# v's bias added by VectorE, v rows normalised by ScalarE two tiles behind, and three transfers and sums moved

## What was changed

- v's bias: the two SEL matmuls of each tile go; the bias row is broadcast into an SBUF tile VB (in the ring slot of panel N_U[1], which is then loaded after the last v tile), and VectorE adds it: PSUM + VB into VR. ScalarE's Gelu then works in place on VR.
- v rows: ScalarE writes the normalised rows (Identity with scale and bias), two tiles behind its Gelu; GpSimd makes the bias -mean*rstd in a third small operation.
- Mixing sums: the four small matmuls are issued before the last v tile, into banks 4 to 7; u and mix exchange banks; the first mix waits for both mixing biases.
- x block 2 is fetched when the last panel of w_ada has landed, no longer panel 3, and weight panels 6 and 7 are issued after block 2 has landed.
- The sum, root and scaling of blocks 2 and 3 sit one GLU unit later.
- xg stores 4 to 7 go out on SyncE's queue; 0 to 3 stay on ScalarE's.

```diff
-N1_SUM = {2: 8, 3: 12, 4: 16}
-N1_ROOT = {2: 9, 3: 13, 4: 17}
-N1_SCALE = {10: (2, 0, 3), 11: (2, 3, 6), 12: (2, 6, 8), 14: (3, 0, 4), 15: (3, 4, 8), 18: (4, 0, 3), ...
+N1_SUM = {2: 9, 3: 13, 4: 16}
+N1_ROOT = {2: 10, 3: 14, 4: 17}
+N1_SCALE = {11: (2, 0, 3), 12: (2, 3, 6), 13: (2, 6, 8), 15: (3, 0, 4), 16: (3, 4, 8), 18: (4, 0, 3), ...
-STAGE_AT = {25: 0, 26: 1, 27: 2, 28: 3, 33: 4, 34: 5, 39: 6}
+STAGE_AT = {25: 0, 26: 1, 27: 2, 28: 3}
+    VB = at("vb", [128, D], F32, WOFF + (N_U[1] % NRING) * 4096)
 # TensorE, v stage
         for i, tt in enumerate(V_ORDER):
+            if i == NTT - 1:
+                mix_sums()
             if i >= 2:
-                e.wait_ge(a_v, i - 1)
+                e.wait_ge(v_va, i - 1)
...
-                e.matmul(o_, lhsT=SEL, rhs=BR[:, h * 512:(h + 1) * 512], start=True, stop=False)
...
-        UB, MB = (4, 5, 0, 1), (6, 7, 2, 3)
+        UB, MB = (2, 3, 0, 1), (4, 5, 6, 7)
...
-            elif u >= 2:
+            elif u == 0:
                 e.wait_ge(v_bt, 2)
             if u == 0:
-                e.wait_ge(v_nb, NTT)
+                e.wait_ge(a_nb, NTT)
 # ScalarE, v stage
         for i in range(NTT):
-            e.wait_ge(pe_v, i + 1)
...
-            act(VR[i % 3], PS[i % 2], AF.Gelu_apprx_tanh).then_inc(a_v, 1)
+            e.wait_ge(v_va, i + 1)
+            act(VR[i % 3], VR[i % 3], AF.Gelu_apprx_tanh).then_inc(a_v, 1)
+            if i >= 2:
+                v_rows(i - 2)      # act(dst, vr, AF.Identity, bias=nmr[:, i:i + 1], scale=rstd[:, i:i + 1])
             if i in CONV_V:
                 conv_round(CONV_V[i])
 # VectorE, v stage
         for i in range(NTT):
-            e.wait_ge(a_v, i + 1)
-            row_stats(VR[i % 3], i % 2, mv[:, i % 2, :]).then_inc(v_mv, 1)
             if i >= 1:
-                v_rows(i - 1)
+                v_stats(i - 1)
+            if i == 0:
+                e.wait_ge(d_vb, 16)
+                e.wait_ge(pe_cs, 8)
+            elif i >= 3:
+                e.wait_ge(a_nb, i - 2)
+            e.wait_ge(pe_v, i + 1)
+            tt_(VR[i % 3], PS[i % 2], VB, ALU.add).then_inc(v_va, 1)
             if i in (8, 9, 11, 12):
                 v_output((8, 9, 11, 12).index(i))
             if i in CONV_V:
                 conv_round(CONV_V[i])
+        v_stats(NTT - 1)
         mix_bias(0)
-        v_rows(16)
         mix_bias(1)
 # GpSimd
-        for n in range(4, 8):
-            load(n)
+        load(4)
+        load(5)
+        e.wait_ge(d_xs[2][1], 16)
+        load(6)
+        load(7)
...
+            e.tensor_scalar(out=nmr[:, i:i + 1], in0=mv[:, i % 2, 0:1], scalar1=rstd[:, i:i + 1], scalar2=-1.0, op0=ALU.mult, op1=ALU.mult).then_inc(p_rsv, 1)
-            if i in (4, 6, 8, 10):
+            if i in (4, 8, 10):
...
+        e.wait_ge(v_va, NTT)
+        load(N_U[1])
 # SyncE
-        e.wait_ge(d_w[3], 16)
+        e.wait_ge(d_ada[KC - 1], 16)
         for b in range(2, NST):
...
         for j in range(0, KC, 2):
+            if j >= 4:
+                stage(j)
+                stage(j + 1)
             gf_store(j)
             gf_store(j + 1)
+            if j == 4:
+                e.wait_ge(pe_ga, glu_last(5) + 1)
+                e.dma_start(out=VB, in_=b_v.partition_broadcast(128)).then_inc(d_vb, 16)
```

More of the change, by code:

```diff
@@ L56 @@
 N1_SQUARE = {5: (2, 0, 4), 6: (2, 4, 8), 10: (3, 0, 8), 12: (4, 0, 4), 14: (4, 4, 8)}
-N1_SUM = {2: 8, 3: 12, 4: 16}
-N1_ROOT = {2: 9, 3: 13, 4: 17}
-N1_SCALE = {10: (2, 0, 3), 11: (2, 3, 6), 12: (2, 6, 8), 14: (3, 0, 4), 15: (3, 4, 8), 18: (4, 0, 3), 19: (4, 3, 6), 20: (4, 6, 8)}
+N1_SUM = {2: 9, 3: 13, 4: 16}
+N1_ROOT = {2: 10, 3: 14, 4: 17}
+N1_SCALE = {11: (2, 0, 3), 12: (2, 3, 6), 13: (2, 6, 8), 15: (3, 0, 4), 16: (3, 4, 8), 18: (4, 0, 3), 19: (4, 3, 6), 20: (4, 6, 8)}
 N1_SAMPLE = 21
@@ L152, in build @@
     vecs = din("vecs", [128, KC, NVEC])
-    rows = din("rows", [4, D])
+    rows = din("rows", [2, D])
+    b_v = din("b_v", [1, D])
     cache = din("cache", [16, 30, D])
@@ L197, in build @@
     rsc = at("rsc", [128, NTT], F32, o); o += 96
+    nmr = at("nmr", [128, NTT], F32, o); o += 96
     negh = at("negh", [128, NTT], F32, o); o += 96
@@ L248, in build @@
     CVS = [at(f"cvs{i}", [16, 8, 64], BF16, OFF_S + 12288 + i * 1024) for i in range(2)]
-    SEL = at("sel", [128, 128], BF16, OFF_S + 14336)
     CVT = at("cvt", [128, NTT, D], BF16, OFF_RC)
@@ L311, in build @@
     d_gf = [sem(f"d_gf{i}") for i in range(KC)]; d_cbb = sem("d_cbb"); d_csd = [sem("d_csd0"), sem("d_csd1")]; d_cvt = sem("d_cvt"); d_ncs = sem("d_ncs")
-    d_wsf = sem("d_wsf"); d_lvg = sem("d_lvg"); d_lvb = sem("d_lvb"); d_taps = sem("d_taps"); v_cvm = sem("v_cvm"); d_cv = sem("d_cv")
+    d_vb = sem("d_vb"); d_wsf = sem("d_wsf"); d_lvg = sem("d_lvg"); d_lvb = sem("d_lvb"); d_taps = sem("d_taps"); v_cvm = sem("v_cvm"); d_cv = sem("d_cv")
     d_xr = [sem(f"d_xr{i}") for i in range(NST)]
@@ L316, in build @@
     v_seq = sem("v_seq"); a_seq = sem("a_seq"); p_seq = sem("p_seq")
-    p_ident = sem("p_ident"); p_mask = sem("p_mask"); v_const = sem("v_const"); v_one = sem("v_one"); v_br = sem("v_br"); v_sel = sem("v_sel"); a_cT = sem("a_cT")
+    p_ident = sem("p_ident"); p_mask = sem("p_mask"); v_const = sem("v_const"); v_one = sem("v_one"); v_br = sem("v_br"); a_cT = sem("a_cT")
     pe_ad = sem("pe_ad"); v_ada = sem("v_ada")
@@ L326, in build @@
     v_tw = sem("v_tw"); a_tw = sem("a_tw"); pe_cp = sem("pe_cp"); pe_cs = sem("pe_cs"); v_cp = sem("v_cp"); v_cs = sem("v_cs")
-    p_ws = sem("p_ws"); pe_v = sem("pe_v"); a_v = sem("a_v"); v_mv = sem("v_mv"); p_rsv = sem("p_rsv"); v_nb = sem("v_nb"); v_cvo = sem("v_cvo")
+    p_ws = sem("p_ws"); pe_v = sem("pe_v"); v_va = sem("v_va"); a_v = sem("a_v"); v_mv = sem("v_mv"); p_vr = sem("p_vr"); p_rsv = sem("p_rsv"); a_nb = sem("a_nb"); v_cvo = sem("v_cvo")
     pe_bt = sem("pe_bt"); a_bsb = sem("a_bsb"); v_bt = sem("v_bt")
@@ L518, in pe_program, with mix_sums @@
         e.wait_ge(v_const, 1)
-        e.wait_ge(v_sel, 3)
-        e.wait_ge(v_br, 2)
+        e.wait_ge(v_br, 1)
+        def mix_sums():
+            e.wait_ge(p_ws, 3)
+            e.wait_ge(v_cp, 32)
+            e.wait_ge(v_cs, 16)
+            for kind in range(2):
+                mm(bank(4 + 2 * kind), onesb, (WT, WTS)[kind].rearrange("p g t -> p (g t)"), 0, 0)
+                mm(bank(5 + 2 * kind), onesb[32:34, :], BR[32:34, kind * 512:(kind + 1) * 512], 0, 0).then_inc(pe_bt, 1)
         for i, tt in enumerate(V_ORDER):
+            if i == NTT - 1:
+                mix_sums()
             if i >= 2:
-                e.wait_ge(a_v, i - 1)
+                e.wait_ge(v_va, i - 1)
             else:
@@ L533, in pe_program @@
                         e.wait_ge(d_w[n % NRING], d_w_at(n))
-                    ins = e.matmul(o_, lhsT=hT[:, k, tt * 128:(tt + 1) * 128], rhs=wide(n)[:, k % 4, :], start=False, stop=k == KC - 1)
+                    ins = mm(o_, hT[:, k, tt * 128:(tt + 1) * 128], wide(n)[:, k % 4, :], k, KC - 1)
             ins.then_inc(pe_v, 1)
@@ L574, in pe_program @@
                 e.wait_ge(a_ug, u - 3)
-            elif u >= 2:
-                e.wait_ge(v_bt, 1)
+            else:
+                e.wait_ge(v_va, NTT - 1 + u // 2)
             for k in range(KC):
@@ L579, in pe_program @@
             ins.then_inc(pe_u, 1)
-            if u == 0:
-                mix_sums()
             if u >= 2:
@@ L611, in pe_program @@
                 e.wait_ge(a_sg, U - 1)
-            elif U == 0:
-                e.wait_ge(a_ug, 37)
             else:
-                e.wait_ge(v_u, 37)
+                e.wait_ge(v_u, 37 + 2 * U)
             for k in range(KC):
@@ L622, in pe_program @@
                 e.wait_ge(v_ab, U - 1)
-            elif U == 0:
-                e.wait_ge(a_ug, 38)
             else:
-                e.wait_ge(v_u, 38)
+                e.wait_ge(v_u, 38 + 2 * U)
             if br == 0:
@@ L883, in act_program, with v_rows @@
                 conv_round(CONV_G[n])
-        stage(7)
-        for i in range(NTT):
-            e.wait_ge(pe_v, i + 1)
[L889 to L892, removed]
-            act(VR[i % 3], PS[i % 2], AF.Gelu_apprx_tanh).then_inc(a_v, 1)
+        def v_rows(i):
+            tt = V_ORDER[i]
+            vr = VR[i % 3]
+            dst = nB[:, tt, :, :].rearrange("p k t -> p (k t)")
+            e.wait_ge(p_rsv, i + 1)
+            if tt == 1:
+                for j in range(4, KC):
+                    e.wait_ge(d_gf[j], 16)
+            elif tt == 13:
+                e.wait_ge(d_xg[4], 16)
+                e.wait_ge(d_xg[5], 16)
+            elif tt == 15:
+                e.wait_ge(v_tw, 10)
+            elif tt == 8:
+                e.wait_ge(d_xg[6], 16)
+                e.wait_ge(d_xg[7], 16)
+            elif tt == 6:
+                e.wait_ge(v_tw, 16)
+            elif tt == 2:
+                e.wait_ge(d_cv, 32)
+            if tt >= 15:
+                act(CVO[tt - 15], vr, AF.Identity, bias=nmr[:, i:i + 1], scale=rstd[:, i:i + 1])
```

(61 more changed lines are left out.)

## The program it belongs to

```python
h = rmsnorm(x) * (1 + scale1) + shift1
proj = h @ w_in + b_in                       # u, v, GLU pair, gate logits
u, v = split(gelu(z)); v = layernorm(v, ln_v_g, ln_v_b)
a = (u * (tril(W_s[g]) @ v + b_s[g])) @ w_pa + b_pa          # chunks of 128 positions
glu = ga * sigmoid(gb)
bb = silu(layernorm(causal_depthwise_conv(glu, width 31))) @ w_pb + b_pb
x = x + gate1 * ((sigmoid(gA) * a + sigmoid(gB) * bb) @ w_o)
x = x + gate2 * swiglu_ffn(rmsnorm(x) * (1 + scale2) + shift2)
y = rmsnorm(x)
```

## Where the time went without the edit

| what | value |
|---|---|
| time, median of 3 | 1169.96 us (1169.6 to 1170.62) |
| profiled execution's own time | 1173.76 us |
| its span, slowest core (core 1) | 1172.7 us |
| spans of the other cores | 1160.4 to 1167.3 us |
| TensorE busy | 1135.1 us, 97% |
| VectorE, ScalarE, GpSimd busy | 536.5, 417.1, 223.2 us |
| TensorE's granted clock, mean of core 1 | 0.986 |
| matmuls that add v's bias | 34, from 198.6 to 280.6 us |
| TensorE's longest wait on acx | 3.65 us, ending at 80.60 us |
| TensorE's wait on cvt, core 1 only | 2.9 us |
| VectorE's 8 operations of one mixing bias | 2.15 us |
| chain of waits, share of TensorE | 87% |

### Profiler output for the unedited kernel

The page is one execution under the profiler, slowest core; times in us unless marked ns, Lnnn a source line. Parts: engine busy times, 40 slices in busy tenths (PEclk is TensorE's granted clock), DMA queues, the critical chain, the costliest instruction groups (busy, mean ns, idle before and its releaser), DMA issues.

```text
span 1172.7 us, 19945 instructions; the slowest of 8 cores (1160.4 to 1172.7 us)
## 1 busy us (share of the span) xinstructions
PE 1135.1 (97%) x7096; PEld 627.0 (53%) x7096; DVE 536.5 (46%) x1060; ACT 417.1 (36%) x686; POOL 223.2 (19%) x288
## 2 busy tenths in 40 slices
PE   4889999999999999999999999999999999999997
PEld 1434576555565555555554545555555555555456
DVE  2445655787874444343445744222233222222376
ACT  4348655442332555612125763111000111111333
POOL 2124100233662000011116600100000000000442
PEclk9889999999999999999999999999999999999999
DMA  9996286341321222455564033611232221111034
GB/s 215 163 253 119 88 183 149 67 92 48 73 37 19 37 37 36 105 140 95 101 139 125 1 73 52 101 25 25 43 54 48 42 37 25 26 26 25 1 144 162
DMA packets 44263, 94.77 MB, mean 81 GB/s; under 512 B 21476, under 2 KB 24804, under 8 KB 43240
## 3 DMA queue, kind: packets, MB, share of 16 engines
q0 software_dynamic: 14400, 51.39, 26.2%
q1 hardware_dynamic: 25064, 34.25, 9.5%
q10 hardware_dynamic: 4704, 7.87, 2.1%
HBM read 129.28 MB, written 17.04 MB: 125 GB/s over the span
## 4 chain that ended last, share of the span: by engine, by line
PE 87%; DMA 7%; DVE 2%; POOL 1%; issue 1%; ACT 1%; ACTq 0%; DVEq 0%; SPq 0%; POOLq 0%
PE ps L384 80%; PE ps L534 5%; DMA W<-wp 4%; DMA xs<-xt 1%; DMA csd<-cvs 1%; PE ps L381 1%; POOL acx L1454 1%; PE ps L529 1%; DVE x1b L1013 1%; DVE xm L1010 0%; POOL adaw L1457 0%; ACT L771 0%; ACT h L771 0%; ACT sqx L771 0%; DVE bt L1013 0%
## 5 line engine op out<-in xcount | busy, mean ns | idle before, releaser
L384 PE MATMUL ps<-hT,W 128*128 128x384 bf16 (+1 forms) x1600 | 324.5, 353 | 2.8 <-ACT hT L771 1.3
L384 PE MATMUL ps<-h,W 128*128 128x384 bf16 (+1 forms) x1760 | 325.0, 348 | 0.5 <-DVE act L1010 0.5
L384 PEld LDWEIGHTS ps<-h,W 128*128 128x128 bf16 x1760 | 171.6, 98 | 151.8 <-issue 1.4
L384 PEld LDWEIGHTS ps<-hT,W 128*128 128x128 bf16 x1600 | 154.2, 99 | 135.3 <-issue 20.2
L1010 DVE TENSOR_TENSOR act<-ps,sg 128x384 bf16<-128x384 f32 (+1 forms) x110 | 67.1, 611 | 241.1 <-PE ps L384 234.6
L1405 POOL DMA_DIRECT2D W<-wp x90 | 49.0, 549 | 665.8 <-PE ps L384 619.9
L771 ACT ACTIVATE sg<-ps 128x384 f32<-128x384 f32 (+1 forms) x110 | 58.5, 532 | 323.3 <-PE ps L384 323.0
L384 PE MATMUL ps<-act,W 128*128 128x384 bf16 (+3 forms) x968 | 163.8, 331 | 0.1
L384 PEld LDWEIGHTS ps<-act,W 128*128 128x128 bf16 x968 | 91.4, 98 | 73.0 <-issue 2.2
L1013 DVE SCALAR_TENSOR_TENSOR x1b<-ps,modT,x1b 128x512 f32<-128x512 f32 (+3 forms) x128 | 78.8, 617 | 109.8 <-PE ps L384 108.9
L771 ACT ACTIVATE sgt<-ps,vecT 128x384 bf16<-128x384 f32 (+1 forms) x80 | 49.4, 623 | 150.9 <-PE ps L384 116.0
(11 more groups left out here) (121 smaller groups left out, 1032.4 us busy)
## 6 DMA issues: line engine op xcount, KB each, us to landing
W<-wp POOLq DMA_DIRECT2D x74, 512.0 KB, 7.7
W<-wp POOLq DMA_DIRECT2D x16, 352.0 KB, 4.2
y<-x1b SPq DMA_DIRECT2D x10, 512.0 KB, 2.8
xs<-xt SPq DMA_DIRECT2D x6, 768.0 KB, 19.9
xg<-stg ACTq DMA_DIRECT2D x8, 576.0 KB, 5.2
x<-xg SPq DMA_DIRECT2D x8, 576.0 KB, 7.8
x1b<-xt SPq DMA_DIRECT2D x3, 1536.0 KB, 17.9
adaw<-wada POOLq DMA_DIRECT2D x8, 512.0 KB, 15.1
```

The lines of the kernel that those rows point to most:

```text
L384: return e.matmul(out, lhsT=lhsT, rhs=rhs, start=k == 0, stop=k == last)
```

## Expected

TensorE, busy for 97% of the span, was taken to bound the kernel. V stage 4, start 4 and xg stores 2 summed to 10 us less, giving 1160 us, range 1153 to 1167.

## Measured

The edit hardly moved the run time (+0.31%).

The changed kernel took 1174.26 us (median of 7, best 1172.37) beside 1170.62 us before (median of 7, best 1168.89): a ratio of 1.0031, 95% interval 1.0018 to 1.0044. It is slower by about 3.6 us, where about 10 us less had been forecast. (On the two chips of the experiments the kernel before took 1173.25 and 1169.67 us, so kernels are compared by their ratio to it.) In a few runs the cores of a die had a lower clock throughout and the time was longer (1245.5 us here, 1252.62 before); the ratios and their intervals leave these runs out.

What follows compares the result with a forecast made beforehand.

Steps and rivals of the forecast that it cites:

- 4 from the v stage: V stage and its end: bias matmuls removed from TensorE, less VectorE's giveback and more idle time, bring about 4 us.
- 34 bias matmuls are 7.2 us of TensorE: V stage: 34 bias matmuls taken away, each 0.21 us of the chain, shorten TensorE's queue by 7.2 us.
- VectorE pays for them and gives back 1 us: V stage: 17 additions replace 17 row writes, VectorE runs close to TensorE's pace and falls behind; 1 us given back.
- About 2 us more idle time at the first mix: End of v stage: first mix waits about 8 us for VectorE's last work, over three u units; about 2 us more idle.
- Start gives 4 us of 6: Start: TensorE's 3.65 us wait for block 2's sum and half clock after it should go, 6 us, counted as 4.
- The caution in the sum: Start: only 4 of 6 us counted, as panels 2 and 3 share DMA engines with block 2, and 6 and 7 come later.
- the 2 us for the stores: Xg stores 4 and 5 on another queue shorten core 1's csd store; the slowest core gains about 2 us.
- The store of small conv results (csd) on core 1 takes less: Core 1: a csd store of 15.05 us, leading to a 2.9 us TensorE wait, should be shorter with xg stores moved.
- The forecast's strongest way to slower: Block 2 delays panels 2 and 3, stalling TensorE some 6 us at unit 4; VectorE paces v stage; about 1173 us.

## Review

### Why the prediction was wrong

The forecast was 1160 us, a gain of about 10 us: 4 from the v stage, 4 from the start, 2 from moving xg stores off the queue of the small conv stores. Measured: 1174.26 beside 1170.62 us, a ratio of 1.0031 (1.0018 to 1.0044), slower.

The main cause is the end of the v stage (in core 6's trace): VectorE, now with an addition of 1.23 us per tile in its loop, drains the last conv round some 4 us late, and the mixing sums, moved ahead of the last v tile and written into the same PSUM banks, make TensorE wait 5.0 us for it. TensorE then runs the sums and the last tile at a granted clock of 0.50, waits 3.5 us for the mixing biases, and runs slow once more. The stretch from the first v product to the first mix grew from 91.5 us to between 96.1 and 97.5. With v's bias left out, so that VectorE adds nothing, and with the sums behind the last tile it was 84.2 us and the kernel 1.05% faster than before. With the v stage put back as it was and the other parts kept, the kernel was 0.36% faster than before, so that the parts in the v stage cost 0.67%, some 8 us. A second cause is at the start: weight panels 6 and 7, held until x block 2 had landed, came late, and with that hold alone removed the changed kernel was 0.53% faster, some 6 us.

- "34 bias matmuls are 7.2 us of TensorE": right. With the givebacks taken away the stretch shortened by 7.3 us.
- "VectorE pays for them and gives back 1 us": this step failed. The forecast named the loop (addition, Gelu, statistics, next addition) and put VectorE at 65 of 73 us, close to TensorE's pace, but the 1 us had no sum behind it, and the loop wasn't followed to its last round, where the conv drain and both mixing biases stand behind it. VectorE was busy for 59.2 of 73 us, not more than forecast, and late all the same: the addition of one tile stands behind the Gelu and the statistics of the tile before it, and toward the end (250 to 260 us) it was busy for 9.6 of 10 us. With the sums behind the last tile, the addition alone cost 6.2 us of the stretch (90.4 against 84.2), six times what I had allowed. Of this, 1.8 us are TensorE's small waits for the additions (four places), 1.4 us the late drain and 2.3 us the longer wait for the biases (3.28 against 0.93); 0.7 us are not accounted for. The addition is dearer than what it replaced, 1.23 us against 0.80 us for the row write, which the forecast had counted. The Trainium skill, "VectorE: DVE Perf Modes", section "The TRN2 errata — SBUF-src ops pay a fixed extra latency per instruction", gives (N+151)/0.96 ns for an fp32 addition of two tensors, by which 1024 columns take 1.22 us, an estimate. The trace agrees with 1.23, though one operand here lies in PSUM.
- What was left out: the four small mixing sums, moved ahead of the last v tile. The prediction put no price on their new place at all. They go into banks 4 to 7 and so wait for the last conv round's drain, with no work queued between. On core 6 that cost a wait of 5.0 us and about 3.5 us at half clock. With the sums put back behind the last tile the kernel was 0.66% faster than the change. By itself the place costs little: with the addition gone the early sums cost 2.3 us, with it 6 to 7.
- "About 2 us more idle time at the first mix": right in size, 3.5 against 1.1 us. The clock behind it was not counted: from the first mix to the end took 883.9 us instead of 882.4. With the bias left out, the two cores whose clock held took 882.4 and 882.5 us over that part and the six whose clock fell 884.1 to 884.2.
- "Start gives 4 us of 6": too high. With only the start's parts and the xg stores kept, the kernel was 0.36% faster, 4.2 us, where this term and the 2 us for the stores were to make 6. The wait of 3.65 us for block 2's sum and the half clock behind it did go. The caution in the sum named panels 6 and 7, and that is where it was lost: held until x block 2 had landed, a panel came up to 3.7 us late (1.6 to 5.6 us on the cores that had it in other runs), with a granted clock of 0.54 behind it on core 6. With that hold alone removed the changed kernel was 0.53% faster, and so 0.22% under the kernel before even with its v stage as it is.
- "The store of small conv results (csd) on core 1 takes less": its longest landing fell from 15.05 to 10.0 us, and no core's TensorE waits for the conv drain in the GLU stage (cvt, 2.9 us on core 1 before) any more. The xg stores were not tried alone, so what they bring by themselves stays open.
- The forecast's strongest way to slower, panels delayed at the start while VectorE paces the v stage and gives its 7 us back, about 1173 us, named the two right places. It had the wrong panels (2 and 3, not 6 and 7), and slower as a whole was given 0.06.

The accounts nearly close. On core 6 the stretch grew by 6.1 us: minus 7.3 for the matmuls, plus 5.0 for the drain, 0.9 for slower sums, 2.65 for the slow last tile, 2.4 for the biases and 1.8 for the additions make 5.4 of it.

### What to carry to other kernels

Before work is moved ahead of a tile, look up which buffers it writes and who must drain them last: a short operation in the queue of the engine that bounds the kernel makes everything behind it wait. An engine with 10 or 20% slack on average isn't on time where its work forms a loop through another engine; add up one round of the loop, and see what waits for its last round. And where a load is held back so that another lands first, find when each of the two is needed: here the held one was needed just as soon.

### What the runs showed of the hardware

Waits of one or two microseconds brought the lower clock on some cores and not on others. With v's bias left out and the sums ahead of the last tile, TensorE of every core waited 1.0 to 1.3 us for the conv drain and, some 12 us later, 2.2 us for the mixing biases. On six cores the granted clock then fell: on core 0 it was 0.50 from 280 to 282 us, and a unit of 8 matmuls took 3.22 us. On cores 1 and 3 the same unit took 1.89 us, and core 1's clock stayed at 1.00. With the addition kept and the sums behind the last tile, a wait of 1.40 us was followed by a granted clock of 0.50 on core 1 (24 matmuls in 6.99 us against 5.35) and by 1.00 on the other seven. That core lost nothing by it: its wait for the biases behind them was 1.65 us where the others had 3.28. With a single wait of 0.93 us in that stretch the next unit ran at the full clock. What decides between the cores isn't shown.
